# A differential-attention layer on eight cores: row sums as one-column products, the last head spread by a product, the last merge in column halves, mask transfers later

## What was changed

The row sums of a head come from eight one-column products, whose results already lie four to a partition, in place of two products with a block of ones, a copy and a trip through HBM. For the last head of the last tile, the two factors are spread over the partitions by an f32 product with a diagonal matrix instead of a store and a broadcast load. The last tile's merge is computed in two column halves, each followed by its two output blocks, with weights also in the idle K and V buffers; seven rather than two of its gate items come ahead of the end of the attention. The mask transfers wait for the first transposed tile to be stored. The k and q weights are stored as bf16 after their first use.

```diff
...
-        onesAB = sb("onesAB", [128, 2, 128], BF16)
+        ones_f = sb("ones_f", [128, 128])
...
+        PWT = Pool("WT", list(PK.units) + list(PV_.units),
+                   list(PK.aps) + [a.rearrange("p t d -> p (t d)") for a in PV_.aps])
...
-            w = VB(PW)
+            w = VB(PWT if SEQ.get("tail") else PW)
             uses[u] = n = uses.get(u, 0) + 1
-            first = 2 if name[0] in ("k", "v", "q") else 1
+            first = 2 if name[0] == "v" else 1
...
-                g.dma(w.ap, A(w_bf[u]), reads=[("wbf", u)], writes=[(w, 0)], prio=2, nbytes=1 << 18)
...
-                lvb, le = VB(PSF), VB(PTH)
-                nsum = len(sums)
...
-                    fns = [MM(bf(lvb), A(onesAB[:, mp, :]), (lambda qa=qa, mp=mp: qa.ap()[:, mp, :]),
...
-                    g.op("pe", 0.431, fns, rd, [(lvb, 0), (le, 1)] if i == 0 else [(lvb, 0)], kind="L", prio=1)
-                head_norm(j, h, pvb, lvb, le)
+                lvb, qa = VB(PSF), sums[0]
+                fns = [MM((lambda i_=i_, lvb=lvb: bank[lvb.ap()][:, i_:i_ + 1]),
+                          (lambda i_=i_, qa=qa: qa.ap()[:, i_ // 4, :].rearrange("p (q f) -> p q f", f=4)[:, :, i_ % 4]),
+                          A(ones_b[:, 0:1])) for i_ in range(8)]
+                g.op("pe", 0.5, fns, [(qa, 0), ("ones_b", 0)], [(lvb, 0)], kind="L", prio=1)
+                head_norm(j, h, pvb, lvb)
...
+        def spread(hs, c0, key):
+            dg, vb = VB(PTH), VB(PSF)
+            g.op("dve", 0.69, TT((lambda: dg.ap().rearrange("k (p f) -> k p f", f=4)),
+                                 A(ident_f[:].unsqueeze(2).broadcast_to([128, 128, 4])),
+                                 (lambda: hs.ap()[:, c0:c0 + 4].unsqueeze(1).broadcast_to([128, 128, 4])), ALU.mult),
+                 [(hs, key), ("ident_f", 0)], [(dg, 0)], 0)
+            g.op("pe", 0.95, MM(bf(vb), A(ones_f[:]), dg.ap), [(dg, 0), ("ones_f", 0)], [(vb, 0)], kind="BC", prio=0)
+            return vb, bf(vb)
...
+            end = j == NT - 1 and h == 7
...
-            fevac((lambda: le.ap()[0:65, :]), (lambda: bank[lvb.ap()][0:65, :]), [(lvb, 0)], [(le, 0)], prio=1)
+            g.op("dve", 0.15, CP((lambda: hs.ap()[:, 0:8]), (lambda: bank[lvb.ap()][:, 0:8])), [(lvb, 0)], [(hs, 0)], 1)
...
-            g.dma(A(l_scr[j, h]), (lambda: le.ap()[0:65:64, :]), reads=[(le, 0)], writes=[("l",) + key], prio=0,
...
-            g.dma((lambda: hs.ap()[:, 0:8].rearrange("p (m f) -> p m f", m=2)),
...
-            g.dma(A(rho_scr.ap()[j, h]), (lambda: hs.ap()[:, 8:12]), reads=[(hs, 1)], writes=[("rho",) + key], prio=0,
...
+            if end:
+                rb, rba_ = spread(hs, 8, 1)
+            else:
+                g.dma(A(rho_scr.ap()[j, h]), (lambda: hs.ap()[:, 8:12]), reads=[(hs, 1)], writes=[("rho",) + key],
+                      prio=0, nbytes=4096)
+                rb = VB(PTH)
+                rba_ = rb.ap
+                g.dma(rb.ap, A(bass.AP(rho_scr, off, [[0, 128], [1, 512]])), reads=[("rho",) + key],
+                      writes=[(rb, 0)], prio=0, nbytes=1 << 18)
...
-            g.op("dve", 0.69, TT((lambda: oe.ap()[:, 1, :]), (lambda: oe.ap()[:, 1, :]), rb.ap, ALU.mult),
...
+            if end:
+                sbv, sba = spread(hs, 20, 4)
...
+                def last():
+                    ot = SEQ["oT", j]
+                    g.op("dve", 0.75, STT((lambda: ot.ap()[:, h, :]), (lambda: oe.ap()[:, 0, :]), gain04[:, 0:1],
+                                          sba, ALU.mult, ALU.mult),
+                         [(oe, 0), (sbv, 0), ("gain04", 0)], [(ot, h)], 0)
...
             g.dma(A(s_scr.ap()[j, h]), (lambda: hs.ap()[:, 20:24]), reads=[(hs, 4)], writes=[("s",) + key], prio=0,
...
-            if j == NT - 1 and h == 7:
...
+                tail = j == NT - 1
+                SEQ["tail"] = tail
...
-                xo, rr, sm = VB(PST), VB(PX), VB(PSM)
+                xo, rr, sm = VB(PX0 if tail else PST), VB(PX0 if tail else PX), VB(PSM)
...
-                g.dma(xo.ap, A(x_own[r0:r0 + 128, :]), writes=[(xo, 0)], prio=2, nbytes=1 << 19)
+                g.dma(xo.ap, A(x_own[r0:r0 + 128, :]), reads=[("attn", 0)] if tail else [], writes=[(xo, 0)], prio=2, nbytes=1 << 19)
...
-                             lambda k: [(ws[k // 2], 0), (mT, k)])
+                             lambda k: [(ws[k // 2], 0), (mT, k, a // 2) if tail else (mT, k)])
...
-            def late():
...
-                ws = [wunit(("pa", m)) for m in range(8)]
-                vbs = [VB(PSA) for _ in range(6)] + [VB(PSF) for _ in range(2)]
...
-                def early_k(m):
-                    for ks in ((0, 1), (2, 3), (4, 5), (6,)):
-                        g.op("pe", 0.2155 * len(ks), [mm(m, k) for k in ks],
-                             [(ws[m], 0), ("attn", 0)] + [(ot, k) for k in ks], [(vbs[m], 0)], kind="F")
-                for m in range(6):
-                    early_k(m)
+            def half(hf):
+                if hf == 0:
+                    st["m"] = bigvb()
+                    st["pa"] = [wunit(("pa", m)) for m in range(8)]
+                mT, ot = st["m"], st["o"]
+                cs = slice(256 * hf, 256 * hf + 256)
                 for m in range(8):
-                    if m >= 6:
-                        early_k(m)
-                    g.op("pe", 0.2155, mm(m, 7), [(ws[m], 0), (ot, 7)], [(vbs[m], 0)], kind="F")
+                    w = st["pa"][m]
+                    vb = pse()
+                    mms = [(MM((lambda vb=vb: bank[vb.ap()][:, 0:256]), wcol(w)(k),
+                               (lambda k=k: ot.ap()[:, k, cs]), start=(k == 0), stop=(k == 7)), 0.11) for k in range(8)]
+                    fgroup(vb, mms, [[(w, 0), (ot, k), ("attn", 0)] for k in range(8)])
...
-                    g.op("dve", 0.75, STT((lambda tha=tha: tha.ap()[:, 0:512]), (lambda tha=tha: tha.ap()[:, 0:512]),
-                                          1.0, bf(vbs[m]), ALU.add, ALU.mult), [(vbs[m], 0)], [(tha, 0)], 2)
-                    g.op("dve", 0.7, TT((lambda m=m: mT.ap()[:, m, :]), (lambda tha=tha: tha.ap()[:, 0:512]),
-                                        (lambda thc=thc: thc.ap()[:, 0:512]), ALU.add), [(tha, 0), (thc, 0)],
...
+                    g.op("dve", 0.45, STT((lambda tha=tha: tha.ap()[:, cs]), (lambda tha=tha: tha.ap()[:, cs]),
+                                          1.0, (lambda vb=vb: bank[vb.ap()][:, 0:256]), ALU.add, ALU.mult),
+                         [(vb, 0)], [(tha, 0)], 2)
+                    g.op("dve", 0.43, TT((lambda m=m: mT.ap()[:, m, cs]), (lambda tha=tha: tha.ap()[:, cs]),
+                                         (lambda thc=thc: thc.ap()[:, cs]), ALU.add), [(tha, 0), (thc, 0)],
+                         [(mT, m, hf)], 2)
...
-            if j == NT - 1:
-                items.append((14.0, late))
...
-            for a in range(4):
-                items.append((3.5, lambda a=a: outp(a)))
+                for hf in range(2):
+                    items.append((7.0, lambda hf=hf: half(hf)))
+                    for a in (2 * hf, 2 * hf + 1):
+                        items.append((3.5, lambda a=a: outp(a)))
+            else:
+                for a in range(4):
+                    items.append((3.5, lambda a=a: outp(a)))
...
+            return fts, ft_
+
+        def masks2(fts, ft_):
...
-                              reads=[(fts[hg], 4 * hg + h) for h in range(4)], writes=[("m", qd, hg)], prio=1)
+                              reads=[(fts[hg], 4 * hg + h) for h in range(4)] + [("uTs", 0)], writes=[("m", qd, hg)],
+                              prio=5)
...
-                          reads=[("m", qd, 0), ("m", qd, 1)], writes=[("Mq", qd)], prio=1)
+                          reads=[("m", qd, 0), ("m", qd, 1)], writes=[("Mq", qd)], prio=3)
...
-        NE = 2
+        NE = 7
...
-        masks()
+        fts, ft_ = masks()
...
+            if j == 0:
+                masks2(fts, ft_)
```

More of the change, by code:

```diff
@@ L559, in build_nc @@
     m_scr = scr("m_scr", [8 * 4 * MSTR], BF16)
-    l_scr = scr("l_scr", [NT, 8, 2, 512], F32).ap()
     rho_scr = scr("rho_scr", [NT, 8, 128, 4], F32)
@@ L580, in build_nc @@
         PSF = Pool("PSF", [(6,), (7,)], [6, 7], fifo=False)
-        PSA = Pool("PSA", [(b,) for b in range(6)], [0, 1, 2, 3, 4, 5], fifo=False)
         PSE = Pool("PSE", [(b,) for b in (6, 7, 4, 5, 0, 1, 2, 3)], [6, 7, 4, 5, 0, 1, 2, 3], fifo=False)
@@ L692, in build_nc @@
         memset(one_f[:], 1.0, "one_f")
-        memset(onesAB[:], 0.0, "onesz")
-        g.op("dve", 0.1, (lambda e: e.memset(onesAB[:, 0, 0:64], 1.0)), [("onesz", 0)], [("onesA", 0)], 0)
-        g.op("dve", 0.1, (lambda e: e.memset(onesAB[:, 1, 64:128], 1.0)), [("onesz", 0)], [("onesB", 0)], 0)
+        memset(ones_f[:], 1.0, "ones_f")
         def bigvb():
@@ L779, in wunit @@
             else:
-                g.dma(w.ap, A(w_bf[u]), reads=[("wbf", u)], writes=[(w, 0)], prio=2, nbytes=1 << 18)
```

(58 more changed lines are left out.)

## The computation

```python
u = layer_norm(x) * (1 + scale) + shift              # scale, shift, gate from c @ w_ada
q, k, v, z_a, bg, cg, xin, z_c = split(u @ w_in)     # 8 heads, two 64-wide q/k maps each, 128-wide v
p = softmax(q @ k.T / 8 + rel_bias[t5_bucket(rel)], causal)      # p[0], p[1] per head
o = (p[0] - lam * p[1]) @ v
o = o * rsqrt(mean(o * o) + eps) * subln_gain * (1 - lambda_init)
y_attn = o * silu(z_a)
y_conv = bg * causal_conv3(cg * xin) * silu(z_c)
merged = sigmoid(u @ w_gate + b_gate)[a] * (y_attn @ w_branch[0]) + [c] * (y_conv @ w_branch[1])
out = layer_norm(2 ** 0.25 * x + (1 + gate) * (merged @ w_out), ln_gain, ln_bias)
```

## Where the time went without the edit

| what | value |
|---|---|
| three timed runs | 4173.89, 3663.04, 4167.78 us |
| profiled execution | 3670.9 us, span 3669.4 us |
| granted TensorE clock, core 0 to core 7 | 0.975 to 0.983 |
| TensorE busy | 3487.8 us, 95% of the span |
| VectorE busy | 2699.5 us, 74% |
| ScalarE busy | 2492.8 us, 68% |
| packets under 512 B | 143595 of 413573 |

### One profiled run, no edit

How to read it: one execution, slowest core, us unless ns; L and a number is a source line. 1 busy time by engine, 2 the same in 40 slices (tenths; PEclk the granted TensorE clock), 3 DMA queues, 4 the chain that set the end, 5 groups by cost and what they waited for, 6 DMA issues and landing times.

```text
span 3669.4 us, 69159 instructions; the slowest of 8 cores (3651.5 to 3669.4 us)
## 1 busy us (share of the span) xinstructions
PE 3487.8 (95%) x18328; PEld 1321.2 (36%) x18328; DVE 2699.5 (74%) x5151; ACT 2492.8 (68%) x2917; POOL 196.0 (5%) x229
## 2 busy tenths in 40 slices
PE   6999889999999998999999999999999999999997
PEld 1443333333333333333333333333333333333333
DVE  4357768788788668876788696776886886886875
ACT  2455667787787675776767776777777677677771
POOL 0000001001000001000010000000000100000000
PEclk8998789999999999999999999999999999999999
DMA  9869898797799788655564565544645644644644
GB/s 247 222 161 231 209 215 174 154 241 172 175 253 210 145 240 230 153 142 152 163 178 130 137 192 141 142 134 138 186 133 141 184 130 128 189 130 128 195 109 130
DMA packets 413573, 629.63 MB, mean 172 GB/s; under 512 B 143595, under 2 KB 177515, under 8 KB 409740
## 3 DMA queue, kind: packets, MB, share of 16 engines
q1 hardware_dynamic: 413196, 625.21, 66.6%
HBM read 521.38 MB, written 103.67 MB: 170 GB/s over the span
## 4 chain that ended last, share of the span: by engine, by line
PE 80%; DMA 8%; issue 3%; ACT 3%; DVE 3%; SPq 3%; POOL 0%; DVEq 0%; ACTq 0%; POOLq 0%
PE ps L29 80%; SPq L160 3%; ACT PBT L43 2%; DMA rho_scr<-HS 1%; DMA TH<-rho_scr 1%; DMA TH<-s_scr 1%; DMA v_scr<-VS 1%; DMA UT<-wpk 1%; DVE QST L48 1%; DMA s_scr<-HS 1%; PE ps L33 1%; DMA BIG<-w_ss 1%; DVE PBT L48 0%; DMA out<-X 0%; DMA q_scr<-QB 0%
## 5 line engine op out<-in xcount | busy, mean ns | idle before, releaser
L43 ACT ACTIVATE PBT<-ps 128x1024 bf16<-128x1024 f32 (+1 forms) x2112 | 2018.3, 1009 | 664.2 <-PE ps L29 530.9
L29 PE MATMUL ps<-PBT,V 128*128 128x512 bf16 (+6 forms) x4608 | 1246.8, 364 | 61.8 <-ACT PBT L43 38.2
L29 PE MATMUL ps<-BIG,W 128*128 128x512 bf16 x4800 | 1257.1, 380 | 9.8 <-DVE X L58 2.6
L48 DVE TENSOR_TENSOR QST<-PBT 128x1024 bf16<-128x1024 bf16 x896 | 616.9, 689 | 387.8 <-ACT PBT L43 378.9
L29 PEld LDWEIGHTS ps<-BIG,W 128*128 128x128 bf16 x4800 | 450.6, 98 | 586.5 <-issue 90.5
L29 PE MATMUL ps<-Q,K 64*128 64x512 bf16 (+6 forms) x4608 | 649.5, 364 | 12.5 <-ACT PBT L43 12.1
L29 PEld LDWEIGHTS ps<-PBT,V 128*128 128x128 bf16 x4608 | 362.4, 98 | 733.7 <-issue 627.6
L48 DVE TENSOR_TENSOR QST<-QST 128x1024 bf16<-128x1024 bf16 x840 | 577.2, 687 | 35.5 <-DVE QST L48 1.4
L29 PE MATMUL ps<-UT,W 128*128 128x512 bf16 x1344 | 358.4, 386 | 0.6 <-ACT QB L43 0.3
L29 PEld LDWEIGHTS ps<-Q,K 64*128 64x128 bf16 x4608 | 143.6, 94 | 471.0 <-issue 457.9
L29 PE MATMUL ps<-W,UT 128*128 128x512 bf16 x896 | 243.3, 395 | 16.2 <-ACT W L43 7.1
(11 more groups left out here) (119 smaller groups left out, 1914.8 us busy)
## 6 DMA issues: line engine op xcount, KB each, us to landing
W<-w_bf SPq DMA_DIRECT2D x680, 256.0 KB, 3.5
V<-v_scr SPq DMA_DIRECT2D x288, 256.0 KB, 4.7
K<-kT_scr SPq DMA_DIRECT2D x288, 256.0 KB, 4.1
UT<-wpk SPq DMA_DIRECT2D x80, 512.0 KB, 11.7
X<-x_all SPq DMA_DIRECT2D x52, 512.0 KB, 6.9
w_bf<-W SPq DMA_DIRECT2D x104, 256.0 KB, 11.7
TH<-rho_scr SPq DMA_DIRECT2D x64, 256.0 KB, 5.6
TH<-s_scr SPq DMA_DIRECT2D x64, 256.0 KB, 6.1
```

The source lines that it names most:

```text
L29: return lambda e: e.matmul(out(), lhsT(), rhs(), start=start, stop=stop)
L43: return e.activation(out(), in_(), func, **kw)
L48: return lambda e: e.tensor_tensor(out(), in0(), in1(), op)
```

## Expected

The prediction took TensorE as full in the middle, so that the first 500 us and the end count. Its terms, 3 + 17 + 15 + 6 = 41 us off 3663, gave 3622 us, range 3588 to 3652.

## On the chip

The kernel now needs 1.2% less time.

| | before | after |
|---|---|---|
| timed runs compared | 3659.99 to 3675.44 us | 3616.32, 3624.6, 3627.93 us |
| ratio, 95% interval | | 0.9883 [0.9849, 0.9917] |
| profiled execution, span of the slowest core | 3669.4 us | 3614.8 us |
| median span of the eight cores | 3659.4 us | 3608.6 us |
| packets under 512 B | 143595 | 125739 |

Three further runs of the changed kernel, 3702 to 4055 us, had cores of one die at a lower granted clock and are left out, as such runs of before are.

The account below looks back on a forecast made before the run.

Parts of the forecast that it names:

- The shorter trip through HBM is off the path: Row sums of each head in the middle: their shorter way through HBM was not expected to save time.
- The term for the products, 3 us: Row-sum products on TensorE in the middle: at most 0.2 us a head, 12 us, about 3 us left after overlap.
- The start, 17 us: Start of the kernel: without mask stores and loads ahead it comes forward some 25 us, less 8 us, net 17 us.
- The give-back: After the start: the moved mask traffic meets the value stores later, which returns 8 us of the some 25 us.
- the rival that the prediction named: Before the first attention: masks' small packets delay value stores and key loads, masks land late, other gains lost, about 3696 us.
- The weights of the third tile, 15 us: From 400 to 500 us, TensorE idle 20.6 us: one bf16 read replaces f32 read, cast and store for k and q, 15 us.
- The end, 6 us: Last merge: VectorE waits 6.99 us; with halves output blocks start during the second half, 6 us net of doubled weight loads.

## Afterwards

### Why the prediction was right, and why most of its terms were not

The time was right: 3622 us was forecast, 0.9888 of 3663 us, and 0.9883 [0.9849, 0.9917] was measured, 43 us less. The way there was luck. The sum was made of 3 us for the row-sum products, 17 us for the start, 15 us for the weights of the third tile, and 6 us at the end, with the trip of the row sums through HBM called off the path. Its large terms came to little, and the two things that made the time, the row sums and the granted clock, were small in it or not in it at all.

**At equal clock the gain is the row sums: a trip through HBM less, and less work for TensorE.** On pairs of cores with a mean granted clock of 0.9835 or more, brought to 0.986 by an estimate of 27 us for 0.01, the kernel before takes 3620 us and the changed kernel 3610 and 3600 us on two chips. The kernel before with the one-column row sums alone takes 3603 us. The change without them, that is with two products by a block of ones, a copy and a trip as before, takes 3623 us: no gain at all. From the store of transposed tile 3 (tiles counted from 0) to the end, the row sums alone save 27.5 of the 29.2 us that the change saves; two kernels with the same order of products differ by 8 us there. Undoing any other part alone left the time where it was: 0.9888 with the masks early, 0.9892 with the k and q weights cast twice, 0.9869 with the old end, within intervals of 0.4 to 1.1% to either side.

**The rest of the 43 us is granted clock.** At equal clock the change is worth 10 to 20 us. In the timed runs the change without the new row sums still measured 0.9929, 26 us less than before, so the row sums are 17 of the 43 us there; alone they measured 0.9918 [0.9860, 0.9976], where the whole change measured 0.9845 [0.9792, 0.9898] on that chip, about half. The slowest core of the kernel before had a mean granted clock of 0.975 in the profiled execution, those of the three runs of the changed kernel 0.980 to 0.988; 0.005 to 0.013 at 27 us for 0.01 is an estimate of 14 to 35 us. One source is in the traces: between 360 and 560 us each core of the kernel before is at half clock for 31 to 51 us, a core of the changed kernel for 14 to 27 us, with block row sums for 7 to 17 us. Another changes from execution to execution: two cores of the kernel before were at 0.81 for over 100 us, none in the first execution of the changed kernel and six in its second. Which part of the change raises the clock is open.

**"The shorter trip through HBM is off the path" is the step that failed.** Adding only a store and a load of the eight sums per partition to the changed kernel cost 25 us after the store of tile 3 and brought it back to 3622 us at equal clock, 0.9952 [0.9910, 0.9993] in all. Of the 25 us, 9 fall at the end, where the added trip stands among weight loads and takes 17.4 us, against 6.5 us in the kernel before. TensorE shows it: after that store it is idle, in the median of the cores, for 94 us in the kernel before, 78 us in the changed kernel and 91 us with the trip added. A head's normalization is a chain of small transfers, and from the store of the sums to that of the factor made from them the median head takes 16.6 us before. In the tiles with little attention, heads follow each other within some 25 to 60 us (196 and 459 us for eight heads in tiles 2 and 4 before), and the static order has to put the later steps elsewhere. That it is waiting buffers that carry the delay to TensorE is argued from these gaps, not shown. At the end the trip cost nothing before: the row sums alone left the end as long as it was, 376.4 against 376.0 us.

**The term for the products, 3 us, was too small.** The prediction put at most 12 us on them and left 3 for overlap. TensorE was busy for 3022 us after the store of tile 3 before, and for 3006 us with the change, 3009 us with the row sums alone: 13 to 15 us less. Adding the two wide products, the copy of 65 rows and a store, with no wait on them, cost 17 us there, all of it busy time, though the timed runs of this kernel, at a higher clock, were within the interval of the whole change (0.9897 against 0.9883). Trip and work are not additive: 25 and 17 us alone, 35 us together.

**The start, 17 us, was worth 1 to 5 us.** Moving the mask transfers brought the first stored tile forward by 18 us, as foreseen, but the second only by 3 us, and the third by 1 us in one execution and 5 us in another. The transfers of the masks, 7 and 13 us of queue time, stood among the row loads between 110 and 136 us, and TensorE was busy for 36.6 us from 100 to 150 us, 42.8 before. The give-back was estimated at 8 us and was nearly the whole. Putting the masks back cost nothing (0.9888), so neither this gain nor the rival that the prediction named, the masks' 16 + 17 us of queue time paid in full later on, is seen in the time. The stores of the k and q weights, also new, took their part: without them tile 2, the third, was stored at 306.8 us, where two executions of the changed kernel took 319.8 and 316.1 us. The traffic itself shows in the rate: in a stretch of 20 us from 37 us before, 100 GB/s moved at a DMA share of 1.23, and 37 GB/s at 1.52 in 5 us from 117 us after. The Trainium skill, "DMA: Bandwidth & Descriptors", Specifications, gives 512 bytes as the least transfer for line rate; the masks go in runs of 127 bf16, 254 bytes, and these rates agree.

**The weights of the third tile, 15 us, were gained in one place and paid for in another, if at all.** The stretch did shrink, by 20 us between the stores of transposed tiles 2 and 3. But the kernel before with the row sums alone shrank by 19 us as well, with its k and q weights read and cast twice. With the weights cast twice, the changed kernel took 16 to 17 us more there and reached the store of tile 2 9 to 13 us earlier, so what is left is 4 to 6 us. How much of the 20 us is the row sums, the weights and the clock is open: equal code took 186 to 208 us there on the cores of one execution.

**The end, 6 us, was worth nothing, though it looks worth 23.** From the last head's queries the change takes 353 us instead of 376. The five gate items and the early halves did not vanish; they went ahead of the end, where TensorE was full. With the old end put back, the last 380 us grew by 26 us and the stretch before it, from the start of tile 5's attention, shrank by 26: 2151.8 against 2151.9 us.

### What to carry to other kernels

When a static order fills the engine that bounds the kernel, work moved to an earlier place is paid for there: compare the sum from a common earlier moment, not the stretch that got shorter. When the granted clock differs between runs, compare cores of equal clock too, or a change of the clock passes for one of the work. A chain of small round trips is not off the path because no engine is seen waiting for it; add the trip once more and look. If only a few bytes have to change from rows to columns, let a product deliver them in the layout in which they are used.

### What the runs showed of the hardware that was not expected

- A store and a load of 4 KB through HBM took 6.5 us from issue to use at the end of the kernel before. With the trip added to the changed kernel it took 17.4 us there, the store 9.1 us and the load 3.7 us to land, among loads of the last weights (DMA share 0.90, 291 GB/s from 3542 to 3560 us).
- Beside 1.0 and 0.5 of 2.4 GHz, the records show a granted clock of 0.81 for up to 216 us at a time, in pairs of neighbouring cores rather than in whole dies: in one execution cores 0 and 1 ran from 330 to 430 us at 0.98 to 0.99 and cores 2 to 7 at 0.81, with equal code. Such stretches mostly fell between 300 and 500 us. With a slope of 26 to 28 us for 0.01 of mean clock, fitted over the pairs of before and of the changed kernel, they help decide which core is slowest.
- Equal code took 186 to 208 us between the stores of tiles 2 and 3 on the cores of one execution (masks early), at granted clocks from 0.99 down to 0.85; the gain of a part is read better after that stretch.
